# Scores of two query blocks in one step, query padding on ScalarE, and three small steps later in a hybrid attention layer

## The chip, the cores and the metric

The kernel runs on one core of a Trainium2 chip. The metric is device time in microseconds (us) of one execution. The engines are called by the names of the profile: PE is TensorE, PEld its weight loads, DVE is VectorE, ACT is ScalarE, POOL is GpSimd, SP is SyncE. Each engine takes its own instructions strictly in order; they are tied together by semaphores.

## What is computed

One layer of a streaming encoder, for a prompt of 512 positions and a sample chunk of 64 positions, 1024 features, all in float32. Cut to what matters here:

```
u = rms_norm(h, g_mix_pre)
qa, ka, va, qb, kb, vb = split(u @ w_in)
# mixer A: 8 heads of 64, band of 8 chunks, bias looked up by clipped distance
oa = softmax(qa @ ka.T / 8 + bias, masked) @ va
# mixer B: 8 heads, two softmax maps each (components of 64), values 128 wide
s  = qb[c] @ kb[c].T / 8 - slope[head] * |q_pos - k_pos|       # c = 0, 1
a  = softmax(s[0]) - lam * softmax(s[1])
ob = rms_norm(a @ vb, diff_subln) * (1 - lam0)
mix = (sigmoid(u @ w_gate) halves * (oa @ w_branch_a, ob @ w_branch_b)) @ w_out
h += rms_norm(mix);  h += rms_norm(relu(rms_norm(h) @ w_up)**2 @ w_down);  h += gated projection of p
```

The sample chunk attends to 512 cached keys and to its own 64. New keys and values are outputs as well.

## The kernel before

Everything is laid out with features on the partitions and the 576 positions (512 of the prompt, 64 of the sample) along the columns. Each large projection is a sum of three matmuls per block of the contraction, with weights and inputs split into a high and a low part. ACT makes the high part of a weight piece (`hi_part`, L632), POOL the low part (`lo_part`, L465). PE executes a projection as steps of 6 matmuls, 128x288 each (L1354). Such a step is called a k-step below.

The attention has 12 units, one after the other: 4 of kind A (two heads of mixer A each) and 8 of kind B (one head of mixer B each). While unit u attends, PE computes the three projections of unit u+1 (v, k, q) in 24 k-steps. They are strewn between the attention's steps by the two tables `A_STEPS` and `B_STEPS`: each entry is a step, its argument, and the number of k-steps that PE does ahead of it. `walk` goes through the table on every engine, so that the table also fixes the order in which ACT, DVE and POOL do their share. The units 6 to 9 (counted from 0) run in hardware loops, where the counts of waits are worked out in registers.

The steps are:

- S i: the scores of query block i (128 queries; block 4 is the sample), two matmuls that lie in the two row halves of PE, one for each head or map m. DVE adds the table of biases and takes the row maximum (`bias`, L1043, one for each m). ACT takes the exponential (`expo`, L684, one for each m). The scores go to `score`, two banks of 512 columns, one for each m.
- V4 and K4: four transpositions each, of v and of k. Both go through the same 512 columns, `turn`. ACT copies them out (L714) to `v_tm` and `k_tm`. T, OT, Tail and CK use `turn` as well. PE waits ahead of each such step until the step before it was copied out (`turn_free`).
- C i (only B): DVE combines the two maps (L1094 to L1101). T (i, m): transposition of the probabilities, which ACT copies to `probT` (L708). AV i: values times probabilities, in `outp`, which DVE scales to `o_tm`.
- OT and Tail: transposition of the outputs of the unit before. Ahead of it, for B, the outputs are normalised: ACT squares them (`square_output`, L692), DVE forms the mean (L1124), POOL takes the power (L531), DVE multiplies (`normalise`, L1128).

At the end of each unit DVE also copies the sample's queries of the next unit into `q_pad` (L1003, L1004), two copies of 64x64 behind the scaling of q (L1000). They are read by S 4. At the start of a B unit POOL makes the table of the next unit (L568, 128x640).

The order at the start of an A unit is: two k-steps, S 0, V4, S 1, a k-step, K4, two k-steps, T (0,0). That of a B unit is: V4, two k-steps, S 0, a k-step, K4, C 0, two k-steps, T (0,0), S 1, C 1, a k-step, AV 0. PE waits in S 0 for k and q of the unit (`proj_free`), in S 1 for DVE's bias of S 0, in K4 for ACT's copy of V4.

Of the kernel before, what the change touches and what calls it, by code (L numbers as in the profile page):

```python
# [29 lines left out]
P = 128  # L30
EPS = 1e-6
# [11 lines left out]

A_STEPS = [("S", 0, 2), ("V4", 0, 0), ("S", 1, 0), ("K4", 0, 1), ("T", (0, 0), 2), ("T", (0, 1), 1),
# [4 lines left out]
B_STEPS = [("V4", 0, 0), ("S", 0, 2), ("K4", 0, 1), ("C", 0, 0), ("T", (0, 0), 2), ("S", 1, 0), ("C", 1, 0),  # L49
# [66 lines left out]
def encoder_layer(nc, x_prompt, x_sample, cache_a_k, cache_a_v, cache_b_k, cache_b_v, p_prompt, p_sample,  # L116
# [63 lines left out]
    with ExitStack() as ctx:  # L180
# [280 lines left out]
        def _(pool):  # L461
# [57 lines left out]

            def unit(u, kind, next_kind, par, prev):  # L520
                steps = A_STEPS if kind == "A" else B_STEPS
                turns = turn_base(u, kind)
                cols = ((u + (0 if kind == "A" else -NA)) * P).value()
                outs = out_a if kind == "A" else out_b
                for name, arg, t in walk(steps, prev is not None):
                    if name == "k" and arg % 4 == 3:
                        lo_part((u + 1) * 6 + (arg // 4 + RING))
                    elif name == "V4" and prev == "B":

                        at_least(pool, o_summed, u + (-NA))  # L530
                        pool.tensor_tensor(o_r[:, :], o_ms[:, 1 - par], neg_half[:, :], ALU.pow).then_inc(o_rooted, 1)  # L531
                    elif name == "Tail":

                        at_least_alone(pool, turn_free, turns + (t + 1))
                        for src, dst_p, dst_s in ((k_tm, outs[0], outs[2]), (v_tm, outs[1], outs[3])):
                            pool.dma_start(dst_p[:, bass.ds(cols, P)].rearrange("(j p) n -> p j n", p=P),
                                           src[:, 0:QB - 1]).then_inc(kv_stored, 16)
                            pool.dma_start(dst_s[:, bass.ds(cols, P)], src[0:SMP, QB - 1]).then_inc(kv_stored, 16)
                    elif name == "CK" and next_kind:

                        at_least_alone(pool, turned, turns + (t + 1))
                        c = cak if next_kind == "A" else cbk
                        col = ((u + (1 if next_kind == "A" else 1 - NA)) * P).value()
                        pool.dma_start(ck[:, :].rearrange("p (j n) -> p j n", n=P),
                                       c[:, bass.ds(col, P)].rearrange("(j p) n -> p j n", p=P)).then_inc(ck_loaded, 16)
                if next_kind:

                    at_least_alone(pool, av_done, (u + 1) * QB)
                    c = cav if next_kind == "A" else cbv
                    col = ((u + (1 if next_kind == "A" else 1 - NA)) * P).value()  # L550
                    pool.dma_start(cv[:, :].rearrange("p (j n) -> p j n", n=P),
                                   c[:, bass.ds(col, P)].rearrange("(j p) n -> p j n", p=P)).then_inc(cv_loaded, 16)
# [10 lines left out]
            def b_unit(u, par, next_kind="B", prev="B"):  # L563
                if next_kind:

                    at_least(pool, tab_ready, u)
                    at_least_alone(pool, biased, u * JOBS)
                    pool.tensor_scalar(tab_b[1 - par][:, :], tab_b[par][:, :], 0.5, None, ALU.mult  # L568
                                       ).then_inc(tab_ready, 1)
                unit(u, "B", next_kind, par, prev)  # L570

# [54 lines left out]
        def _(act):  # L626
# [46 lines left out]
            for n in range(2, 6):  # L673
                hi_part(Count(RING + n))

            def unit(u, kind, par, prev):
                steps = A_STEPS if kind == "A" else B_STEPS
# [9 lines left out]

                def square_output(i):

                    np_ = rows(i)  # L690
                    at_least(act, out_free, u * QB + (i + 1))
                    act.activation(o_sq[0:np_, i % 2], o_tm[par][0:np_, i], ACT.Square,  # L692
                                   accum_out=o_ms[0:np_, par, i:i + 1]).then_inc(o_squared, 1)

                for name, arg, t in walk(steps, prev is not None):
                    if name == "AV" and kind == "B" and arg:

                        square_output(arg - 1)
                    if name == "k" and arg % 4 == 3:
                        hi_part((u + 1) * 6 + (arg // 4 + RING))  # L700
                    elif name == "S":
                        for m in range(2 if arg < QB - 1 else 1):
# [6 lines left out]
                    elif name in ("V4", "K4"):  # L709
# [4 lines left out]
                        act.activation(dst[:, 0:QB - 1].rearrange("p j n -> p (j n)"), turn[:, 0:SEQ], ACT.Copy  # L714
                                       ).then_inc(turn_free, 1)
                    elif name == "CK":
                        at_least(act, turned, turns + (t + 1))
# [4 lines left out]
                    elif name == "Tail" and prev is not None:  # L722
                        at_least(act, tail_copied, u)
                        out_hi(u + (-1), prev, turn[:, 2 * P:2 * P + SMP], slice(SEQ, T))
                if kind == "B":
                    square_output(QB - 1)

# [15 lines left out]
            unit(Count(NU - 2), "B", 0, "B")  # L743
            unit(Count(NU - 1), "B", 1, "B")


# [174 lines left out]
        def _(dve):  # L921
# [69 lines left out]
            def projected(u, n, gates=False, pieces=None):  # L991
# [7 lines left out]
                else:  # L999
                    dve.scalar_tensor_tensor(out=halves(dst), in0=acc[b], scalar=0.125, in1=halves(x_row[:, :]),  # L1000
                                             op0=ALU.mult, op1=ALU.mult).then_inc(proj_free[b], 1)
                    at_least(dve, proj_free[b], (u * 3 + (PJ_IN + n - b)).over(2) + 1)
                    dve.tensor_copy(q_pad[par][0:64, 0:SMP], dst[0:64, SEQ:T])  # L1003
                    dve.tensor_copy(q_pad[par][64:P, SMP:2 * SMP], dst[64:P, SEQ:T]).then_inc(q_padded, 1)  # L1004

# [24 lines left out]
            def unit(u, kind, par, prev):  # L1030
# [3 lines left out]
                def bias(i, m):  # L1034

                    n, b = keys(i), i % 2
                    at_least_alone(dve, scored, u * JOBS + (2 * i + m + 1))


                    parts = [(slice(0, P), m, TW - n)] if i < QB - 1 else [(slice(0, SMP), 0, 0), (slice(SMP, P), 1, SMP)]  # L1040
                    for rs, head, first in parts:
                        tab = tab_a[par][rs, head, first:first + n] if kind == "A" else tab_b[par][rs, first:first + n]
                        last = dve.tensor_tensor_reduce(prob[b][m][rs, 0:n], score[rs, 512 * m:512 * m + n], tab,  # L1043
                                                        -1.0, 3e38, ALU.add, ALU.min, neg_max[rs, b, m:m + 1])
# [21 lines left out]
                for name, arg, t in walk(steps, prev is not None):  # L1066
                    if name == "k" and arg % 8 == 7:
                        projected(u + 1, arg // 8, u.const == NU - 1)
                    elif name == "S":
                        if arg == 0:  # L1070
                            at_least(dve, tab_ready, u + int(kind == "A"))
                        for m in range(2 if arg < QB - 1 else 1):
# [15 lines left out]
                    elif name == "C":  # L1088
# [13 lines left out]
                                                 scalar=c_map[0:np_, b:b + 1], in1=prob[b][0][0:np_, 0:n],  # L1102
                                                 op0=ALU.mult, op1=ALU.add).then_inc(combined, 1)
                    elif name == "AV":
                        i, b, np_ = arg, arg % 2, rows(arg)
# [11 lines left out]
                        else:  # L1117
                            at_least(dve, av_done, u * QB + (i + 1))
                            dve.tensor_scalar(o_tm[par][0:np_, i], outp[0:np_, 0:P], r_sum[0:np_, b, 0:1], None,
                                              ALU.mult).then_inc(out_free, 1)  # L1120
                if kind == "B":

                    at_least(dve, o_squared, (u + (1 - NA)) * QB)
                    dve.tensor_scalar(o_ms[:, par], o_ms[:, par], 1.0 / P, EPS, ALU.mult, ALU.add).then_inc(o_summed, 1)  # L1124

# [33 lines left out]


            normalise(Count(NU - 1), 1)
            dve.wait_ge(av_done, NU * QB)
# [171 lines left out]
        def _(pe):  # L1334
# [90 lines left out]
            def unit(u, kind, par, prev):  # L1425
# [4 lines left out]
                def scores(i, m):  # L1430
                    n, h = keys(i), slice(64 * m, 64 * m + 64)

                    at_least_alone(pe, biased, u * JOBS + (2 * i + m - 1 if i else 0))
                    pe.matmul(score[:, 512 * m:512 * m + n], qT[par][h, P * i:P * i + P], kT[par][h, 0:n],  # L1434
                              start=True, stop=True).then_inc(scored, 1)
# [9 lines left out]
                for name, arg, t in walk(steps, prev is not None):  # L1445
# [3 lines left out]
                    if t is not None:  # L1449
                        at_least_alone(pe, turn_free, turns + t)  # L1450
                    if name == "S":
                        if arg == 0:

                            for n in (1, 2):
                                job = u * 3 + (PJ_IN + n)
                                b = job.mod(2)
                                at_least(pe, proj_free[b], (job + (-b)).over(2) + 1)
                        if arg == QB - 1:
# [231 lines left out]
```

## Time and profile before

| | us |
|---|---|
| median of 3 runs | 1174.48 (1174.08 to 1174.96) |
| profiled execution, own time | 1173.4 |
| its span | 1171.8 |
| PE busy in the span | 1141.7 (97%) |
| PEld busy | 1085.8 (93%) |
| DVE / ACT / POOL busy | 482.7 / 426.5 / 504.0 |
| attention, 43 to 450 us: PE busy | 402.77 of 407 |
| mean granted PE clock | 0.993 of 2.4 GHz |

The span is that of the instructions. A busy PE in the table is one that has an instruction in work, not one at its peak, since matmuls overlap. In a timeline a row is a run of like instructions: start, duration, engine, line, operation, what is written and read, count, and in brackets idle time of the engine before it with what ended it. The distance from one row's start to the next row's start says how long PE was held by a step.

### The profile page before, as it was taken

Reading aid. Unit: us, or ns where it says so; the run is one execution under the profiler, and the core shown is the slowest. Engines: PE = TensorE matmul, PEld = TensorE weight load, DVE = VectorE, ACT = ScalarE, POOL = GpSimd, SP = SyncE. Lnnn points to the kernel's source line nnn. Section 1 sums busy time; section 2 is a strip of 40 time slices with the busy share of each in tenths; the row PEclk is TensorE's granted clock in tenths of the full one; section 3 lists DMA queues with packets and bytes.
Section 4 is the critical chain, followed back from the end, with each engine's and each line's share of the span. In section 5 each row is a group of like instructions: output and inputs, shape, how many; then the busy total and the mean of one; then the engine's idle time right before and its main releaser. Section 6 shows DMA issues by size and latency. Waiting matters only on the chain.

```text
span 1171.8 us, 22786 instructions
## 1 busy us (share of the span) xinstructions
PE 1141.7 (97%) x8318; PEld 1085.8 (93%) x8318; DVE 482.7 (41%) x908; ACT 426.5 (36%) x905; POOL 504.0 (43%) x420
## 2 busy tenths in 40 slices
PE   6999999999999999999999899999999999999897
PEld 5888988888888889999999899999999999999897
DVE  3433344555554662112442367214313511442655
ACT  6344444444445444232223353212222221233352
POOL 4533334344543533333445554544434443444641
PEclk9999999999999999999999999999999999999899
DMA  7322222223223222232222212322222222222122
GB/s 218 110 85 90 79 84 70 69 84 93 84 77 88 84 84 64 81 101 81 81 81 82 62 55 74 106 81 81 81 82 86 82 81 81 81 81 86 48 73 81
DMA packets 165097, 98.78 MB, mean 84 GB/s; under 512 B 6393, under 2 KB 160242, under 8 KB 165042
## 3 DMA queue, kind: packets, MB, share of 16 engines
q1 hardware_dynamic: 160114, 83.62, 24.6%
q0 software_dynamic: 4928, 14.42, 3.7%
q8 instruction: 35, 0.57, 0.2%
q14 instruction: 20, 0.16, 0.0%
HBM read 88.57 MB, written 11.02 MB: 85 GB/s over the span
## 4 chain that ended last, share of the span: by engine, by line
PE 91%; DVE 6%; ACT 1%; issue 1%; DMA 1%; SPq 0%; DVEq 0%; ACTq 0%
PE proj L1354 75%; PE turn_out L1516 3%; PE score L1434 3%; PE turn_out L1495 2%; PE turn_out L1511 1%; DVE wide L1220 1%; PE turn_out L1466 1%; PE score L1441 1%; DVE hT L1249 1%; ACT prob L684 1%; DMA x_tm<-x_sample 1%; DVE prob L1043 1%; PE score L1382 1%; PE turn_out L1528 1%; DVE act_lo L1238 1%
## 5 line engine op out<-in xcount | busy, mean ns | idle before, releaser
L465 POOL TENSOR_TENSOR w_lo<-w_raw,w_hi 128x512 fp32r<-128x512 f32 x292 | 394.2, 1353 | 585.8 <-ACT w_hi L632 585.4
L1354 PE MATMUL proj<-act_hi,w_hi 128*128 128x288 f32 x1600 | 362.4, 308 | 8.6 <-DVE act_lo L1238 3.5
L1354 PE MATMUL proj<-act_lo,w_hi 128*128 128x288 f32 x1600 | 344.1, 297 | 0.0
L1354 PE MATMUL proj<-act_hi,w_lo 128*128 128x288 f32 x1600 | 343.4, 296 | 0.0
L632 ACT ACTIVATE w_hi<-w_raw 128x512 fp32r<-128x512 f32 x292 | 182.2, 627 | 378.8 <-PE proj L1354 377.8
L1354 PEld LDWEIGHTS proj<-act_hi,w_hi 128*128 128x128 f32 x1600 | 255.2, 190 | 29.2 <-issue 16.6
L1354 PEld LDWEIGHTS proj<-act_hi,w_lo 128*128 128x128 f32 x1600 | 258.8, 190 | 0.0
L1354 PEld LDWEIGHTS proj<-act_lo,w_hi 128*128 128x128 f32 x1600 | 258.7, 190 | 0.0
L1354 PE MATMUL proj<-mid_hi,w_lo 128*128 128x288 f32 x640 | 137.3, 295 | 0.0
L1354 PE MATMUL proj<-mid_hi,w_hi 128*128 128x288 f32 x640 | 137.3, 295 | 0.0
L1354 PE MATMUL proj<-mid_lo,w_hi 128*128 128x288 f32 x640 | 137.2, 295 | 0.0
L1354 PEld LDWEIGHTS proj<-mid_hi,w_hi 128*128 128x128 f32 x640 | 102.5, 188 | 0.2 <-DVE mid_lo L1277 0.2
L1354 PEld LDWEIGHTS proj<-mid_lo,w_hi 128*128 128x128 f32 x640 | 102.6, 188 | 0.0
L1354 PEld LDWEIGHTS proj<-mid_hi,w_lo 128*128 128x128 f32 x640 | 102.5, 188 | 0.0
L684 ACT ACTIVATE prob<-prob,neg_max 128x128 f32<-128x128 f32 (+4 forms) x108 | 62.6, 580 | 100.8 <-DVE neg_max L1043 100.8
L1296 DVE TENSOR_TENSOR wide<-proj,wide 128x576 f32 x24 | 18.2, 758 | 124.1 <-PE proj L1354 124.1
L708 ACT ACTIVATE probT<-turn_out 128x512 f32<-128x512 f32 (+3 forms) x88 | 37.9, 430 | 46.4 <-PE turn_out L1495 35.8
L1274 DVE SCALAR_TENSOR_TENSOR up_a<-up_t 128x576 f32<-128x576 f32 x32 | 52.3, 1633 | 1.1
L837 ACT ACTIVATE mid_hi<-up_a 128x576 f32 (+1 forms) x32 | 22.0, 687 | 69.9 <-DVE up_a L1274 69.9
L1043 DVE CUSTOM_DVE_ANT_0 prob<-score,tab_b 128x128 f32<-128x128 f32 (+4 forms) x80 | 41.1, 541 | 14.1 <-PE score L1434 10.8
L1516 PE MATMUL turn_out<-v_tm,probT 128*128 128x64 f32 (+1 forms) x320 | 45.1, 280 | 0.1
L1516 PEld LDWEIGHTS turn_out<-v_tm,probT 128*128 128x128 f32 x320 | 39.8, 191 | 5.4 <-ACT probT L708 4.1
(203 smaller groups left out, 1082.9 us busy)
## 6 DMA issues: line engine op xcount, KB each, us to landing
w_raw<-w_in SPq DMA_DIRECT2D x72, 256.0 KB, 2.9
w_raw<-w_up SPq DMA_DIRECT2D x64, 256.0 KB, 2.8
w_raw<-w_down SPq DMA_DIRECT2D x64, 256.0 KB, 2.8
w_raw<-w_gate SPq DMA_DIRECT2D x32, 256.0 KB, 2.7
w_raw<-w_branch_b SPq DMA_DIRECT2D x16, 256.0 KB, 2.9
w_raw<-w_out SPq DMA_DIRECT2D x16, 256.0 KB, 2.8
w_raw<-w_ple_gate SPq DMA_DIRECT2D x16, 256.0 KB, 2.8
out<-k_tm POOLq DMA_DIRECT2D x12, 256.0 KB, 3.7
```

What stands on the lines that cost most here:

```text
L465: pool.tensor_tensor(w_lo[:, slot], w_raw[:, slot], w_hi[:, slot].bitcast(F32), ALU.subtract).then_inc(lo_done, 1)
L632: act.activation(w_hi[:, slot], w_raw[:, slot], ACT.Copy).then_inc(hi_done, 1)
L684: act.activation(prob[b][m][0:np_, 0:n], prob[b][m][0:np_, 0:n], ACT.Exp, scale=-1.0, bias=neg_max[0:np_, b, m:m + 1], accum_out=sums[0:np ...
L708: act.activation(probT[m][0:np_, 0:n], turn[0:np_, 0:n], ACT.Copy).then_inc(turn_free, 1)
L837: act.activation(block_of(mid_hi, n), up_a[:, :], ACT.Copy).then_inc(up_hi, 1)
L1043: last = dve.tensor_tensor_reduce(prob[b][m][rs, 0:n], score[rs, 512 * m:512 * m + n], tab, -1.0, 3e38, ALU.add, ALU.min, neg_max[rs, b, m ...
L1274: dve.scalar_tensor_tensor(out=up_a[:, :], in0=up_t[:, :], scalar=0.0, in1=up_t[:, :], op0=ALU.max, op1=ALU.mult).then_inc(up_ready, 1)
L1296: dve.tensor_tensor(halves(d), acc[b], halves(d), ALU.add).then_inc(proj_free[b], 1)
L1354: last = pe.matmul(out[:, h], w[:, slot, at], x[:, k, HALF * h:HALF * h + HALF], start=(k == 0 and s == 0), stop=(k == blocks - 1 and s == 2))
L1434: pe.matmul(score[:, 512 * m:512 * m + n], qT[par][h, P * i:P * i + P], kT[par][h, 0:n], start=True, stop=True).then_inc(scored, 1)
L1495: last = pe.transpose(turn[:, P * j:P * j + P], prob[i % 2][0 if i == QB - 1 else m][:, P * j:P * j + P], ident[:, :])
L1516: last = pe.matmul(outp[:, c], probT[m][:, P * j:P * j + P], v_tm[:, j, c], start=(j == 0), stop=(j == i))
```

## The change

There is a new step S01 in place of S 0 and S 1. It stands one k-step behind the last AV of the unit before, ahead of V4. Its four matmuls lie side by side in `score`: block 0 in the columns 0 to 127 of each bank, block 1 in the columns 128 to 383. They don't wait for biases in between. DVE begins its four biases when all four are done, and ACT's four exponentials stand in its order ahead of the copies of V4 and K4. One k-step stands between S01 and V4, and one between V4 and K4. The number of k-steps per unit stays 24.

The copies into `q_pad` go from DVE to ACT, and stand behind the copy of K4. For B, the square of the last output block goes from the end of the unit to the place behind the copy of K4 in the next unit, DVE's mean behind its C 0, POOL's power from V4 to AV 0. POOL makes the next table at AV 2, not at the start of the unit.

```diff
-A_STEPS = [("S", 0, 2), ("V4", 0, 0), ("S", 1, 0), ("K4", 0, 1), ("T", (0, 0), 2), ("T", (0, 1), 1),
+A_STEPS = [("S01", 0, 1), ("V4", 0, 1), ("K4", 0, 1), ("T", (0, 0), 2), ("T", (0, 1), 1),
...
 # POOL
-                    elif name == "V4" and prev == "B":
+                    elif name == "AV" and arg == 0 and prev == "B":
                         at_least(pool, o_summed, u + (-NA))
                         pool.tensor_tensor(o_r[:, :], o_ms[:, 1 - par], neg_half[:, :], ALU.pow).then_inc(o_rooted, 1)
+                    elif name == "AV" and arg == 2 and after_av2:
+                        after_av2()
...
 # ACT
+                    elif name == "S01":
+                        for i in range(2):
+                            for m in range(2):
+                                expo(i, m)
...
+                        if name == "K4":
+                            if prev == "B":
+                                square_output(u + (-1), 1 - par, QB - 1)
+                            pad_queries(u, par)
...
-                if kind == "B":
-                    square_output(QB - 1)
...
 # DVE, projected
-                    dve.tensor_copy(q_pad[par][0:64, 0:SMP], dst[0:64, SEQ:T])
-                    dve.tensor_copy(q_pad[par][64:P, SMP:2 * SMP], dst[64:P, SEQ:T]).then_inc(q_padded, 1)
...
 # DVE, bias
-                    at_least_alone(dve, scored, u * JOBS + (2 * i + m + 1))
+                    first_col = 512 * m + (P if i == 1 else 0)
+                    at_least_alone(dve, scored, u * JOBS + (4 if i < 2 else 2 * i + m + 1))
...
+                        if i == 0 and prev == "B":
+                            mean_outputs(u + (-1), 1 - par)
...
 # PE
-                    at_least_alone(pe, biased, u * JOBS + (2 * i + m - 1 if i else 0))
+                    at_least_alone(pe, biased, u * JOBS + (2 * i + m - 1 if i > 1 else 0))
...
+                    if name == "S01":
...
+                        for i in range(2):
+                            scores(i, 0)
+                            scores(i, 1)
```

On PE, at the start of the second B unit (`kT`, `qT`, `vT` are the projected keys, queries and values, `ident` marks a transposition, the groups of three L1354 are k-steps), before:

```order
L1466 MATMUL turn_out<-ident,vT 128x128 x4
L1354 MATMUL proj<-act_hi,w_hi 128x288 x2
L1354 MATMUL proj<-act_hi,w_lo 128x288 x2
L1354 MATMUL proj<-act_lo,w_hi 128x288 x2
L1354 MATMUL proj<-act_hi,w_hi 128x288 x2
L1354 MATMUL proj<-act_hi,w_lo 128x288 x2
L1354 MATMUL proj<-act_lo,w_hi 128x288 x2
L1434 MATMUL score<-kT,qT 128x128 x2
L1354 MATMUL proj<-act_hi,w_hi 128x288 x2
L1354 MATMUL proj<-act_hi,w_lo 128x288 x2
L1354 MATMUL proj<-act_lo,w_hi 128x288 x2
L1466 MATMUL turn_out<-ident,kT 128x128 x4
```

On PE at the same place now, from behind the last AV of the unit before and one k-step:

```order
L1457 MATMUL score<-kT,qT 128x128 x2
L1457 MATMUL score<-kT,qT 128x256 x2
L1376 MATMUL proj<-act_hi,w_hi 128x288 x2
L1376 MATMUL proj<-act_hi,w_lo 128x288 x2
L1376 MATMUL proj<-act_lo,w_hi 128x288 x2
L1492 MATMUL turn_out<-ident,vT 128x128 x4
L1376 MATMUL proj<-act_hi,w_hi 128x288 x2
L1376 MATMUL proj<-act_hi,w_lo 128x288 x2
L1376 MATMUL proj<-act_lo,w_hi 128x288 x2
L1492 MATMUL turn_out<-ident,kT 128x128 x4
```

The scores of both blocks stand ahead of V4, and K4 follows V4 with one k-step in between, not three and the scores.

On ACT, at the start of the same unit (`prob` are the probabilities, `o_sq` the squares of the outputs), before:

```order
L692 ACTIVATE o_sq,o_ms<-o_tm 64x128
L714 ACTIVATE v_tm<-turn_out 128x512
L684 ACTIVATE prob,sums<-prob,neg_max 128x128 x2
L714 ACTIVATE k_tm<-turn_out 128x512
L632 ACTIVATE w_hi<-w_raw 128x512
L708 ACTIVATE probT<-turn_out 128x128
L684 ACTIVATE prob,sums<-prob,neg_max 128x256 x2
```

On ACT at the same place now:

```order
L701 ACTIVATE prob,sums<-prob,neg_max 128x128 x2
L701 ACTIVATE prob,sums<-prob,neg_max 128x256 x2
L728 ACTIVATE v_tm<-turn_out 128x512
L728 ACTIVATE k_tm<-turn_out 128x512
L682 ACTIVATE o_sq,o_ms<-o_tm 64x128
L690 ACTIVATE q_pad<-qT 64x64
L691 ACTIVATE q_pad<-qT 64x64
L634 ACTIVATE w_hi<-w_raw 128x512
L722 ACTIVATE probT<-turn_out 128x128
```

All four exponentials stand ahead of the copy of V4, and the square and the padding stand between the copy of K4 and the first copy of probabilities.

## Rows read from the trace of the kernel before

**Rows 1.** Windows: stretch, length, busy us of PE, PEld, DVE, ACT, POOL; clock.

```profile
43.00:450.00 407.00, 402.77 (x2872) 354.17 (x2871) 198.21 (x582) 189.23 (x517) 168.01 (x166) 1.00 0.27 82
```

**Rows 2.** Timeline of PE, start of the third A unit.

```profile
112.24 0.53 PE L1354 MATMUL proj<-act_hi,w_hi 128*128 128x288 f32 x2
...
114.02 0.49 PE L1434 MATMUL score<-kT,qT 64*128 64x128 f32 x4
114.44 0.66 PE L1466 MATMUL turn_out<-ident,vT 128*128 128x128 f32 x4
...
115.84 0.53 PE L1354 MATMUL proj<-act_hi,w_hi 128*128 128x288 f32 x2
...
116.75 0.60 PE L1466 MATMUL turn_out<-ident,kT 128*128 128x128 f32 x4
117.10 0.51 PE L1354 MATMUL proj<-act_hi,w_hi 128*128 128x288 f32 x2
...
118.78 0.27 PE L1495 MATMUL turn_out<-ident,prob 128*128 128x128 f32 x1
```

**Rows 3.** Timeline of ACT, same stretch.

```profile
114.99 0.40 ACT L684 ACTIVATE prob<-prob,neg_max 128x128 f32<-128x128 f32 x1 [3.25 <-DVE neg_max L1043]
...
115.77 0.58 ACT L714 ACTIVATE v_tm<-turn_out 128x512 f32<-128x512 f32 x1
116.25 0.50 ACT L684 ACTIVATE prob<-prob,neg_max 128x256 f32<-128x256 f32 x1
...
116.74 0.50 ACT L684 ACTIVATE prob<-prob,neg_max 128x256 f32<-128x256 f32 x1
...
117.38 0.60 ACT L714 ACTIVATE k_tm<-turn_out 128x512 f32<-128x512 f32 x1
118.24 0.63 ACT L632 ACTIVATE w_hi<-w_raw 128x512 fp32r<-128x512 f32 x1 [0.26 <-PE proj L1354]
```

**Rows 4.** Timeline of DVE, same stretch.

```profile
111.84 1.30 DVE L1003 COPY q_pad<-qT 64x64 f32<-64x64 f32 x1
...
114.65 0.29 DVE L1043 CUSTOM_DVE_ANT_0 prob<-score,tab_a 128x128 f32<-128x128 f32 x1 [0.50 <-PE score L1434]
```

**Rows 5.** Timeline of PE, starts of the first three B units.

```profile
183.24 0.66 PE L1466 MATMUL turn_out<-ident,vT 128*128 128x128 f32 x4
...
190.49 0.38 PE L1516 MATMUL turn_out<-v_tm,probT 128*128 128x128 f32 x2
...
219.41 0.66 PE L1466 MATMUL turn_out<-ident,kT 128*128 128x128 f32 x4 [0.31 <-ACT v_tm L714]
...
221.70 0.70 PE L1434 MATMUL score<-kT,qT 64*128 64x256 f32 x4
222.33 0.53 PE L1354 MATMUL proj<-act_hi,w_hi 128*128 128x288 f32 x2
...
248.46 0.66 PE L1466 MATMUL turn_out<-ident,vT 128*128 128x128 f32 x4
...
256.64 0.38 PE L1516 MATMUL turn_out<-v_tm,probT 128*128 128x128 f32 x2
```

**Rows 6.** Timeline of ACT, second B unit.

```profile
218.47 0.31 ACT L692 ACTIVATE o_sq<-o_tm 64x128 f32<-64x128 f32 x1 [3.25 <-DVE o_tm L1063]
...
218.78 0.57 ACT L714 ACTIVATE v_tm<-turn_out 128x512 f32<-128x512 f32 x1
```

**Rows 7.** Timeline of DVE, second and third B unit.

```profile
222.43 0.42 DVE L1043 CUSTOM_DVE_ANT_0 prob<-score,tab_b 128x256 f32<-128x256 f32 x1 [1.28 <-PE score L1434]
...
251.12 0.34 DVE L1063 SCALAR_TENSOR_TENSOR o_tm<-o_second,neg_lam,o_tm 64x128 f32<-64x128 f32 x1
```

**Rows 8.** Timeline of PE, first A unit.

```profile
44.84 0.91 PE L1434 MATMUL score<-kT,qT 64*128 64x256 f32 x4 [0.68 <-DVE neg_max L1043]
```

**Rows 9.** Timeline of POOL, third B unit.

```profile
250.06 1.85 POOL L568 TENSOR_SCALAR tab_b<-tab_b 128x640 f32<-128x640 f32 x1
```

**Rows 10.** Groups of ACT by form, 43 to 450 us: count, busy us, mean ns, idle before.

```profile
L732 ACT ACTIVATE oa_hi<-turn_out 128x64 fp32r<-128x64 f32 x4 | 0.8, 204 | 0.6 <-DVE k_tm L1080 0.6
```

More of the change, by code:

```diff
@@ L48 @@
            ("AV", 4, 2)]
-B_STEPS = [("V4", 0, 0), ("S", 0, 2), ("K4", 0, 1), ("C", 0, 0), ("T", (0, 0), 2), ("S", 1, 0), ("C", 1, 0),
+B_STEPS = [("S01", 0, 1), ("V4", 0, 1), ("K4", 0, 1), ("C", 0, 0), ("T", (0, 0), 2), ("C", 1, 0),
            ("AV", 0, 1), ("S", 2, 1), ("T", (1, 0), 2), ("OT", 0, 1), ("S", 3, 0), ("C", 2, 2), ("Tail", 0, 1),
@@ L518, in _, with unit @@
             finish_table(1)
-            def unit(u, kind, next_kind, par, prev):
+            def unit(u, kind, next_kind, par, prev, after_av2=None):
                 steps = A_STEPS if kind == "A" else B_STEPS
@@ L563, in b_unit, with next_table @@
             def b_unit(u, par, next_kind="B", prev="B"):
-                if next_kind:
+                def next_table():
                     at_least(pool, tab_ready, u)
@@ L569, in b_unit @@
                                        ).then_inc(tab_ready, 1)
-                unit(u, "B", next_kind, par, prev)
+                unit(u, "B", next_kind, par, prev, after_av2=next_table if next_kind else None)
             b_unit(Count(NA), 0, prev="A")
@@ L674, in _, with square_output, pad_queries @@
                 hi_part(Count(RING + n))
+            def square_output(u, par, i):
+                np_ = rows(i)
+                at_least(act, out_free, u * QB + (i + 1))
+                act.activation(o_sq[0:np_, i % 2], o_tm[par][0:np_, i], ACT.Square,
+                               accum_out=o_ms[0:np_, par, i:i + 1]).then_inc(o_squared, 1)
+            def pad_queries(u, par):
+                job = u * 3 + (PJ_IN + 2)
+                b = job.mod(2)
+                at_least(act, proj_free[b], (job + (-b)).over(2) + 1)
+                act.activation(q_pad[par][0:64, 0:SMP], qT[par][0:64, SEQ:T], ACT.Copy)
+                act.activation(q_pad[par][64:P, SMP:2 * SMP], qT[par][64:P, SEQ:T], ACT.Copy).then_inc(q_padded, 1)
             def unit(u, kind, par, prev):
@@ L686, in expo @@
                                    accum_out=sums[0:np_, b, m:m + 1]).then_inc(exped, 1)
[L688 to L693, printed above, removed]
                 for name, arg, t in walk(steps, prev is not None):
                     if name == "AV" and kind == "B" and arg:
-                        square_output(arg - 1)
+                        square_output(u, par, arg - 1)
                     if name == "k" and arg % 4 == 3:
                         hi_part((u + 1) * 6 + (arg // 4 + RING))
+                    elif name == "S01":
+                        for i in range(2):
+                            for m in range(2):
+                                expo(i, m)
                     elif name == "S":
@@ L744, in _ @@
             unit(Count(NU - 1), "B", 1, "B")
+            square_output(Count(NU - 1), 1, QB - 1)
             def gate(n, p):
@@ L1001, in projected @@
                                              op0=ALU.mult, op1=ALU.mult).then_inc(proj_free[b], 1)
-                    at_least(dve, proj_free[b], (u * 3 + (PJ_IN + n - b)).over(2) + 1)
-                    dve.tensor_copy(q_pad[par][0:64, 0:SMP], dst[0:64, SEQ:T])
-                    dve.tensor_copy(q_pad[par][64:P, SMP:2 * SMP], dst[64:P, SEQ:T]).then_inc(q_padded, 1)
             for n in range(2):
@@ L1042, in bias @@
                         tab = tab_a[par][rs, head, first:first + n] if kind == "A" else tab_b[par][rs, first:first + n]
-                        last = dve.tensor_tensor_reduce(prob[b][m][rs, 0:n], score[rs, 512 * m:512 * m + n], tab,
+                        last = dve.tensor_tensor_reduce(prob[b][m][rs, 0:n], score[rs, first_col:first_col + n], tab,
                                                         -1.0, 3e38, ALU.add, ALU.min, neg_max[rs, b, m:m + 1])
@@ L1068, in unit @@
                         projected(u + 1, arg // 8, u.const == NU - 1)
+                    elif name == "S01":
+                        at_least(dve, tab_ready, u + int(kind == "A"))
+                        for i in range(2):
+                            for m in range(2):
+                                bias(i, m)
                     elif name == "S":
-                        if arg == 0:
-                            at_least(dve, tab_ready, u + int(kind == "A"))
                         for m in range(2 if arg < QB - 1 else 1):
@@ L1120, in unit, with mean_outputs @@
                                               ALU.mult).then_inc(out_free, 1)
-                if kind == "B":
-                    at_least(dve, o_squared, (u + (1 - NA)) * QB)
-                    dve.tensor_scalar(o_ms[:, par], o_ms[:, par], 1.0 / P, EPS, ALU.mult, ALU.add).then_inc(o_summed, 1)
+            def mean_outputs(u, par):
+                at_least(dve, o_squared, (u + (1 - NA)) * QB)
+                dve.tensor_scalar(o_ms[:, par], o_ms[:, par], 1.0 / P, EPS, ALU.mult, ALU.add).then_inc(o_summed, 1)
             def normalise(u, par):
@@ L1158, in gate @@
                                   ).then_inc(proj_free[b], 1)
+            mean_outputs(Count(NU - 1), 1)
             normalise(Count(NU - 1), 1)
@@ L1431, in scores @@
                     n, h = keys(i), slice(64 * m, 64 * m + 64)
-                    at_least_alone(pe, biased, u * JOBS + (2 * i + m - 1 if i else 0))
-                    pe.matmul(score[:, 512 * m:512 * m + n], qT[par][h, P * i:P * i + P], kT[par][h, 0:n],
+                    first_col = 512 * m + (P if i == 1 else 0)
+                    at_least_alone(pe, biased, u * JOBS + (2 * i + m - 1 if i > 1 else 0))
+                    pe.matmul(score[:, first_col:first_col + n], qT[par][h, P * i:P * i + P], kT[par][h, 0:n],
                               start=True, stop=True).then_inc(scored, 1)
@@ L1450, in unit @@
                         at_least_alone(pe, turn_free, turns + t)
[L1451 to L1457, printed above, removed]
+                    if name == "S01":
+                        for n in (1, 2):
+                            job = u * 3 + (PJ_IN + n)
+                            b = job.mod(2)
+                            at_least(pe, proj_free[b], (job + (-b)).over(2) + 1)
+                        for i in range(2):
+                            scores(i, 0)
+                            scores(i, 1)
+                    elif name == "S":
                         if arg == QB - 1:
```

## The prediction

> **What bounds the kernel now.** I read the windows first. In the attention, the only stage whose code changes, PE is busy for 402.77 of 407 us, while DVE and ACT are busy for less than half of it and POOL for about two fifths [rows 1]. So the other engines cost time only where PE stands still for them, and moving work from DVE to ACT pays only through such places. Idle time of PE in the whole stage is 4.2 us, and that caps what shorter waits can give; beyond it there is only time that PE loses at the seams between kinds of matmuls. I then read the timeline of PE unit by unit, from start to start, with ACT and DVE beside it. In an A unit PE runs from the last AV of the unit before to the k-steps behind K4 in 4.86 us (112.24 to 117.10) [rows 2], without a wait that the view names, except in the first unit, where S 1 waits 0.68 us for DVE's bias [rows 8]. In a B unit the stretch from V4 to the first AV takes 7.25 us in the first unit and 8.18 us in the third [rows 5]. Over the eight units it is 7.58 us in the mean, of which these two are the shortest and the longest. Most of the surplus over 7.25 us is what PE waits for: K4 for ACT's copy of V4, which stands behind the last square, behind DVE's tail of the unit, behind the copies into the padding [rows 4 to 6].
>
> **What the change saves on PE.** I price the new order first as though nothing waited. A pair of scores holds PE for 0.42 us with 128 columns (114.02 to 114.44) [rows 2] and for 0.63 us with 256 (221.70 to 222.33) [rows 5]; S01 is 1.05 us. A lone k-step behind scores is 0.91 us (115.84 to 116.75), and I take the same behind V4. The k-step ahead of S01 I take at 0.98, an estimate: 0.91, and most of the 0.10 by which two k-steps ahead of scores (1.78, from 112.24 to 114.02) exceed two ahead of a transposition (1.68, from 117.10 to 118.78). A transposition of four blocks between k-steps is 0.35 (116.75 to 117.10) [rows 2]. So from the last AV to the k-steps behind K4: 0.98 + 1.05 + 0.91 + 0.35 + 0.91 + 0.35 = 4.55 us, against 4.86 in an A unit: 0.31 saved, four times 1.24. The first unit also loses its 0.68. In a B unit 1.68 for two k-steps and 0.91 for T (0,0) and the next one follow: 4.55 + 1.68 + 0.91 = 7.14 against the mean 7.58, 0.44 saved, eight times 3.5. In all 5.4 us.
>
> **The new wait.** K4 transposes into the columns that V4 used, so PE must wait until ACT has copied V4 out. Until now two exponentials stood ahead of that copy in an A unit and none in a B unit; now there are four, and they can't begin before the last of the four score matmuls and a bias. From the start of S01: the second pair starts at 0.42. A bias starts 0.73 behind the start of its pair (221.70 to 222.43) [rows 5, 7], thus at 1.15. The first exponential starts 0.34 behind the start of its bias (114.65 to 114.99) [rows 3, 4], at 1.49. Two exponentials of 128 columns take 0.78 (114.99 to 115.77), two of 256 take 2 x 0.49 (116.25 to 116.74) [rows 3]; the copy of V4 starts at 3.25. It takes 0.58, and PE resumes 0.06 behind its end (219.35 to 219.41) [rows 5, 6], at 3.89. PE is at K4 at 1.05 + 0.91 + 0.35 + 0.91 = 3.22. The wait is 0.67 us, in each of the 12 units. DVE's three later biases (0.29 and 0.42 each) stay ahead of the exponentials. Queued behind the wait on PE is all that follows: k-steps, T (0,0), AV 0. No other engine makes it up, since PE is the one that sets the end. Bounds: 0.5, if the bias starts as soon behind the last pair as it does behind a 128-column pair (0.63, 114.02 to 114.65), with the remaining exponentials a little closer; 0.9, if a loop's register work delays bias, copy and resumption by 0.1 each.
>
> **The rest.** Behind the copy of K4, ACT now has the last square (0.31) [rows 6], two paddings, the high part of a weight piece (0.63) [rows 3], and only then the copy of T (0,0) that AV 0 waits for. ACT has no padding in the trace before. The nearest row on that engine and width is 0.20 us [rows 10]; the far end is the 1.30 us of the copy on DVE [rows 4]. I take 0.20 because it is the same engine. Then the chain from K4's start is 0.63 to the copy (116.75 to 117.38), 0.60, 0.31, 0.40, 0.63 = 2.57, and about 0.3 more for the copy of T (0,0): 2.87. PE is at AV 0 at 0.35 + 1.68 + 0.91 = 2.94. The cover is just there; in the loop units I expect 0.1 to 0.3 us of waiting. I put 0.7 us for it in all, and 0.4 us for the later resumption of K4 there. An A unit has no square and so 0.3 us more cover.
>
> DVE is rid of the two copies. It only gains slack, because its biases wait for PE's scores anyway; without them its tail of a B unit ends ahead of the first bias of S01. The mean behind C 0 makes DVE wait for the square, with C 1 queued behind it, which T (1,0) needs, but only four k-steps, AV 0 and S 2 later. POOL's power then follows a low part and is still ahead of OT. The table (1.85 us) [rows 9] moves into a stretch where POOL is idle, with S 4, AV 3 and AV 4 still ahead of its reader. All this I cost at nothing.
>
> **Sum.** -5.4 + 12 x 0.67 + 0.7 + 0.4 = +3.7 us. Against the profiled execution's own 1173.4 that is 1177.1. The median of the runs is 1.1 above that execution, so I predict **1178.2 us**. In the wait w the sum is 12w - 4.3.
>
> **A rule against the change.** The end of a B unit shows a DVE instruction with two SBUF inputs that runs its usual 0.34 us (251.12) inside POOL's 1.85 us for the table (250.06 to 251.91) [rows 7, 9]. So moving the table beside the combination C 3 should cost nothing. The Trainium skill ("SBUF — State Buffer", Who interferes with whom) says that a DVE instruction with two SBUF inputs contends with a GpSimd instruction that reads SBUF; by it C 3 could be held up. The row speaks against it for this table, and the rival below keeps a small chance.
>
> **The rivals.**
> - *Faster: K4's wait stays below a quarter of a microsecond.* The mechanism is that ACT has copied V4 out about when PE gets there, so that only the savings at the seams are left. Without any wait the sum is -4.3, or 1170.2. The point is w = 0.36 for no change, and 0.16 for faster by 0.2%. For it speaks that PE has two k-steps and V4 to do meanwhile, 2.17 us; against it that ACT alone has 1.76 us of exponentials and 0.58 of copy in order, which is more before any latency is counted. 9%.
> - *No change: the wait is 0.2 to 0.55.* The exponentials and the latencies pack closer than their rows, or the seams save more than I took. About 1174.5 to 1176.8. 20%.
> - *Forecast*: w from 0.55 to 0.95, 1176.8 to about 1182. 62%.
> - *Slower still by ACT's queue behind K4.* If a padding takes 0.5 us and not 0.2, AV 0 waits 0.6 more in 8 units: +4.8 and 1183. 5%.
> - *Slower still by the table.* If C 3 is blocked by it, T (3,0) waits for up to 1.85 us in up to seven units. With half of these hit, +6.5 and 1184.7. 4%.
>
> **How the numbers follow.** About 0.2% (2.3 us) is what a measurement can tell from no change. Slower is 62 + 5 + 4 = 71%, the same 20%, faster 9%. The range leaves out the faster case and the two slow tails: 1174.6 to 1182. Its low end is w = 0.37, its high end w = 0.9 with another 0.25 us in each of the four loop units.
>
> **What would show it.** In the timeline after: four score matmuls within 1.05 us; a PE idle of 0.6 to 0.8 us ahead of each of 12 K4, released by ACT's copy of V4; no wait any more at S 1 of the first unit; the distance from the last AV to AV 0 of a B unit at 7.8 us. If K4 starts 3.2 us behind S01, the wait is not there and I am wrong by its whole price. If the wait is there and the time is still no longer, the seams or waits further on saved more than I gave them.

## The result and the profile after

The changed kernel takes **1177.80 us** in the median (1176.77 to 1181.86), the kernel before, run beside it, 1174.28 (1172.14 to 1175.10). The ratio is 1.0040 with a 95% interval of 1.0029 to 1.0052: 3.5 us slower, where 1178.2 was predicted. The profiled execution of after took 1177.61 us (before 1173.4).

The window over the attention, in after (stretch, length, busy us of PE, PEld, DVE, ACT, POOL, clock), stands against [rows 1]:

```profile
43.00:450.00 407.00, 394.33 (x2835) 347.21 (x2836) 174.90 (x551) 189.03 (x533) 166.18 (x164) 1.00 0.27 81
```

DVE is busy for 23 us less in the stretch (198.21 to 174.90). Some 20 of them are the two copies of padding, which took 1.28 and 0.38 us in the mean of 12. Nobody gains by it: PE's idle time in the stretch has grown from 4.2 to 12.7 us. PE's waits name where (line waited at, releaser: total us, times, longest):

```profile
PE turn_out L1492 <- ACT v_tm L728: 9.2, 12, 1.1
...
PE turn_out L1521 <- DVE prob L1119: 0.7, 3, 0.3
```

The first row is the new wait at K4, in all 12 units. The same view of before has the same releaser, with less than a tenth of it:

```profile
PE turn_out L1466 <- ACT v_tm L714: 0.7, 2, 0.4
```

The second row of after is new too: three transpositions T (3,0) that wait for DVE's combination C 3. The wait of 0.68 us at the first S 1 [rows 8] is gone.

Timeline of PE in the third A unit of after (start, duration, engine, line, operation, operands, count, idle before and what ended it), against [rows 2]:

```profile
112.91 0.53 PE L1376 MATMUL proj<-act_hi,w_hi 128*128 128x288 f32 x2
...
113.90 0.93 PE L1457 MATMUL score<-kT,qT 64*128 64x128 f32 x8
114.75 0.53 PE L1376 MATMUL proj<-act_hi,w_hi 128*128 128x288 f32 x2
...
115.65 0.60 PE L1492 MATMUL turn_out<-ident,vT 128*128 128x128 f32 x4
116.01 0.51 PE L1376 MATMUL proj<-act_hi,w_hi 128*128 128x288 f32 x2
...
117.74 0.66 PE L1492 MATMUL turn_out<-ident,kT 128*128 128x128 f32 x4 [0.69 <-ACT v_tm L728]
118.15 0.51 PE L1376 MATMUL proj<-act_hi,w_hi 128*128 128x288 f32 x2
```

S01 takes 0.85 us (113.90 to 114.75), and K4 starts 3.84 us behind the start of S01. From the last AV to the k-steps behind K4 the unit now takes 5.24 us (112.91 to 118.15), not 4.86. ACT in the same stretch, against [rows 3]:

```profile
115.34 0.40 ACT L701 ACTIVATE prob<-prob,neg_max 128x128 f32<-128x128 f32 x1 [2.94 <-DVE neg_max L1058]
...
115.74 0.39 ACT L701 ACTIVATE prob<-prob,neg_max 128x128 f32<-128x128 f32 x1
...
116.13 0.49 ACT L701 ACTIVATE prob<-prob,neg_max 128x256 f32<-128x256 f32 x1
...
116.62 0.49 ACT L701 ACTIVATE prob<-prob,neg_max 128x256 f32<-128x256 f32 x1
...
117.11 0.57 ACT L728 ACTIVATE v_tm<-turn_out 128x512 f32<-128x512 f32 x1
118.43 0.60 ACT L728 ACTIVATE k_tm<-turn_out 128x512 f32<-128x512 f32 x1 [0.74 <-PE turn_out L1492]
118.92 0.24 ACT L690 ACTIVATE q_pad<-qT 64x64 f32<-64x64 f32 x1
119.18 0.25 ACT L691 ACTIVATE q_pad<-qT 64x64 f32<-64x64 f32 x1
```

This is the chain of the prediction link by link: four exponentials without a gap, the copy of V4 3.21 us behind S01, its end at 117.68, PE 0.06 later. V4 itself was done long before, since PE had already started the next k-step at 116.01.

A B unit shows the same. PE, second B unit of after, against [rows 5]:

```profile
218.07 0.53 PE L1376 MATMUL proj<-act_hi,w_hi 128*128 128x288 f32 x2
...
219.06 0.93 PE L1457 MATMUL score<-kT,qT 64*128 64x128 f32 x8
...
222.90 0.65 PE L1492 MATMUL turn_out<-ident,kT 128*128 128x128 f32 x4 [0.70 <-ACT v_tm L728]
...
225.90 0.38 PE L1542 MATMUL turn_out<-v_tm,probT 128*128 128x128 f32 x2
```

From the last AV to AV 0: 7.83 us (218.07 to 225.90), where 7.8 was predicted. In the four units that run in the loops K4 starts later still, 3.93 to 4.28 us behind the start of S01. The longest of the 12 waits is there, in the fourth B unit:

```profile
289.92 0.63 PE L1492 MATMUL turn_out<-ident,kT 128*128 128x128 f32 x4 [1.13 <-ACT v_tm L728]
```

For the experiments one more number is read from PE's timeline: the length of a unit, from its predecessor's AV 4 to its own. For after the three A units behind the first give 35.85, 35.85 and 35.95 us (before 35.50 each), and the eight B units together 266.72 (before 262.60).

### The profile page after: what moved, and what is told of

It reads as the page before. It is cut to its first block, busy times and chain, and to the rows that moved or that the text cites. A ratio compares the mean times of both kernels' runs of the same rounds, so it can differ in the third digit from the quotient of the medians.

```text
span 1176.0 us, 22766 instructions
## 1 busy us (share of the span) xinstructions
PE 1136.8 (97%) x8318; PEld 1082.2 (92%) x8318; DVE 460.9 (39%) x884; ACT 429.7 (37%) x929; POOL 504.7 (43%) x420
## 4 chain that ended last, share of the span: by engine, by line
PE 88%; DVE 6%; ACT 3%; issue 2%; DMA 1%; SPq 0%; ACTq 0%; DVEq 0%
PE proj L1376 74%; PE turn_out L1542 3%; PE score L1457 3%; ACT prob L701 2%; PE turn_out L1521 2%; PE turn_out L1537 1%; DVE wide L1242 1%; DVE prob L1058 1%; DVE hT L1271 1%; DMA x_tm<-x_sample 1%; PE turn_out L1492 1%; PE score L1464 1%; PE turn_out L1554 1%; PE score L1404 1%; DVE c_map L1114 1%
```

## The experiments

Theory K says that the loss is K4's wait for ACT's copy of V4. Rival R says that it comes from the steps that were moved (table, square, mean, power, padding).

**V4 copied earlier.** Only ACT's order is changed:

```diff
 # ACT, S01
-                        for i in range(2):
-                            for m in range(2):
-                                expo(i, m)
+                        for m in range(2):
+                            expo(0, m)
 # ACT, behind the copy of V4
+                        if name == "V4":
+                            for m in range(2):
+                                expo(1, m)
```

> The changed kernel, but ACT copies V4 out between the two exponentials of block 0 and the two of block 1, not behind all four. PE's order is the same. Theory K (K4's wait for ACT's copy is the whole loss): the copy of V4 can end some 2.85 us behind the start of S01, PE gets to K4 at 2.99, so the wait of about 0.9 us goes in all 12 units, about -10 us; a part comes back at AV 0, because the square, the paddings and the copy of T (0,0) come behind the later exponentials and the copy of K4: 1 to 2 us. About 1168.5 (1167 to 1171). Rival R (the loss comes from the moved steps: square, mean, power, padding, table): K4's wait may go, but PE then waits further on, 1177 +- 1.

Measured: 1169.02 us; 0.9960 of the kernel before (0.9947 to 0.9974). So ACT's order alone turns a loss of 3.5 us into a gain of about 5. PE and ACT in the second B unit of this run, and its row of the waits:

```profile
214.80 0.93 PE L1459 MATMUL score<-kT,qT 64*128 64x128 f32 x8
...
216.91 0.51 PE L1378 MATMUL proj<-act_hi,w_hi 128*128 128x288 f32 x2
...
217.84 0.66 PE L1494 MATMUL turn_out<-ident,kT 128*128 128x128 f32 x4
...
217.19 0.60 ACT L727 ACTIVATE v_tm<-turn_out 128x512 f32<-128x512 f32 x1
217.69 0.50 ACT L701 ACTIVATE prob<-prob,neg_max 128x256 f32<-128x256 f32 x1
...
PE turn_out L1494 <- ACT v_tm L727: 0.2, 1, 0.2
```

K4 now comes 0.93 us behind the start of its k-step, 3.04 behind the start of S01 (214.80), without a wait. In the loop units it comes 3.21 to 3.30 us behind S01. The A units fall to 35.06 us (0.79 less than after), the B units to 260.77 in all (5.95 less). Theory K holds, R falls.

**S01 without the moves.** The kernel before, with the step tables and the scores of after; padding, square, mean, power and table at their old places:

```diff
-B_STEPS = [("V4", 0, 0), ("S", 0, 2), ("K4", 0, 1), ("C", 0, 0), ...
+B_STEPS = [("S01", 0, 1), ("V4", 0, 1), ("K4", 0, 1), ("C", 0, 0), ...
```

> The kernel before with the step S01 alone: padding stays on DVE, square, mean, power and table stay at their old places. Theory K: K4 still waits for ACT's copy behind four exponentials; the A units as in the changed kernel, the B units worse, since DVE's biases stand behind its tail and the two copies of 1.30 us, and the exponentials behind the square: about 1.5 us more in seven B units, 1187 (1183 to 1190). Rival R (the moved steps are the loss): without them the seams that S01 saves are a gain, 1174 or less.

Measured: 1189.46 us, 1.0132 (1.0117 to 1.0148), near the end of the expected range. The wait at K4 has doubled, and in two units it is followed by a lower clock of PE. The row of the waits, PE in the second and the fifth B unit, and windows in the second, the third and the fifth (the number behind the counts of POOL is the granted clock):

```profile
PE turn_out L1478 <- ACT v_tm L718: 19.1, 12, 2.6
...
225.83 1.07 PE L1478 MATMUL turn_out<-ident,kT 128*128 128x128 f32 x4 [2.19 <-ACT v_tm L718]
226.55 0.83 PE L1362 MATMUL proj<-act_hi,w_hi 128*128 128x288 f32 x2
227.18 0.68 PE L1362 MATMUL proj<-act_hi,w_lo 128*128 128x288 f32 x2
...
333.35 0.63 PE L1478 MATMUL turn_out<-ident,kT 128*128 128x128 f32 x4 [2.37 <-ACT v_tm L718]
...
225.50:227.00 1.50, 1.17 (x6) 1.18 (x7) 0.77 (x3) 0.34 (x2) 0.00 (x0) 0.64 0.02 5
227.00:229.50 2.50, 2.50 (x13) 2.50 (x13) 0.00 (x0) 1.16 (x2) 0.36 (x1) 0.53 0.00 0
...
264.00:266.00 2.00, 2.00 (x10) 1.99 (x10) 0.00 (x0) 0.58 (x2) 1.27 (x1) 0.50 0.00 0
...
333.20:335.20 2.00, 1.85 (x15) 1.88 (x16) 0.53 (x2) 0.99 (x3) 0.00 (x0) 1.00 0.00 0
```

Behind the idle time of 2.19 us PE gets about half its clock, the level of 1.2 GHz, for some three microseconds: a row of two matmuls takes 0.68 us and not 0.42. The same follows the 2.58 us of idle time in the third B unit, but not the 2.37 us in the fifth. An estimate from PE's rows up to AV 0: the two units lose some 3 us by it. The wait at K4 itself is 9.9 us longer than in after. The moves are what keeps S01 affordable in the B units.

**The moves without S01.** The kernel before with padding on ACT and square, mean, power and table later; scores and step tables as before.

> The kernel before with the moves alone: padding on ACT, square, mean, power and table later; the scores of blocks 0 and 1 stay apart, at their old places. Theory K: the old waits at K4 in the B units, which stood behind DVE's padding and the square, go (up to 2 us), and C 3 beside the later table costs about 1 us: 1172 to 1174. Rival R (the moved steps are the loss): 1177 or more.

Measured: 1171.01 us, 0.9983 (0.9973 to 0.9994), a microsecond under the expected range: I had left out the 0.7 us that goes at the first S 1. No wait for a copy of V4 is left. The moves alone are a gain, so R falls a second time.

**The padding alone.**

```diff
 # ACT, behind the copy of K4
+                        if name == "K4":
+                            pad_queries(u, par)
...
 # DVE
...
-                    dve.tensor_copy(q_pad[par][0:64, 0:SMP], dst[0:64, SEQ:T])
-                    dve.tensor_copy(q_pad[par][64:P, SMP:2 * SMP], dst[64:P, SEQ:T]).then_inc(q_padded, 1)
```

> The kernel before with one move alone: the two copies of the padding go from DVE to ACT, behind the copy of K4. Square, mean, power and table stay at their old places, and the scores apart. The moves together gave 1171.0, of which the late table takes about 1.2. Theory P (the padding is what held up DVE's tail, and with it the last square and the copy of V4): the waits at K4 and at S 1 of the first unit go, 1170 to 1171. Rival Q (the square ahead of V4's copy is what makes K4 wait): only the wait of 0.7 in the first unit goes, 1173.5.

Measured: 1171.15 us, 0.9971 (0.9958 to 0.9983). All the waits of PE that the view names in the attention of this run:

```profile
PE turn_out L1535 <- ACT probT L716: 1.1, 4, 0.3
PE turn_out L1502 <- issue: 0.8, 4, 0.3
```

Theory P holds: with the copies off DVE, its tail, the square behind it and the copy of V4 come early enough, though the square still stands ahead of that copy. Of the moves, the padding carries the gain. The eight B units take 259.89 us here and 261.22 with all the moves; the 1.33 us in between are about what the late table costs (below). The moved square, mean and power add nothing that these runs can tell.

**One k-step more ahead of K4.** In both tables:

```diff
-("K4", 0, 1), ("T", (0, 0), 2)
+("K4", 0, 2), ("T", (0, 0), 1)
```

(in B_STEPS with C 0 between the two).

> The changed kernel with one k-step moved from ahead of T (0,0) to ahead of K4, so that two k-steps stand between V4 and K4 and one between K4 and T (0,0). Nothing else moves. Theory K: PE gets to K4 about 0.9 us later, when ACT has copied V4 out; the wait falls to about 0.05 us in 12 units, about -9.5 us, of which T (0,0) gives back nothing or little, as ACT's copy of K4 starts 0.6 us behind K4 and one k-step is 0.9 us long: 1168 to 1170. Rival R (another cause): the time stays at 1177 +- 1, and PE idles at another place.

Measured: 1171.70 us, 0.9977 (0.9968 to 0.9987). The wait is gone except for 0.3 us in one unit, as K says, but the time is 1.7 us above the range I gave. I had said that T (0,0) would give back little. PE and ACT in the fourth B unit, the one with that wait:

```profile
285.21 0.63 PE L1492 MATMUL turn_out<-ident,kT 128*128 128x128 f32 x4 [0.34 <-ACT v_tm L728]
...
286.82 0.30 PE L1521 MATMUL turn_out<-ident,prob 128*128 128x128 f32 x1 [0.19 <-issue]
...
285.88 0.60 ACT L728 ACTIVATE k_tm<-turn_out 128x512 f32<-128x512 f32 x1 [0.29 <-PE turn_out L1492]
```

K4 still starts when ACT lets it; the gain is the k-step that now fits into the wait. Part of it goes again at T (0,0), which needs K4 copied out and has one k-step ahead of it. In the A units and the straight B units T (0,0) starts some 0.1 us behind the end of that copy, and 0.1 us is lost (a k-step of 0.96, not 0.88). In the loop units it starts 0.34 us behind (286.48 to 286.82), and the k-step ahead takes 1.22. The view puts that to "issue" and not to ACT, so the copy alone doesn't account for it; what does, was not tried.

**The table back at the start of the unit.**

```diff
-                unit(u, "B", next_kind, par, prev, after_av2=next_table if next_kind else None)
+                if next_kind:
+                    next_table()
+                unit(u, "B", next_kind, par, prev)
```

> The changed kernel with POOL's table back at the start of the unit. In the changed kernel T (3,0) of three B units waits 0.4 us more than before, since the combination C 3 takes 1.19 us beside the table (0.75 before). Theory: the table causes it; C 3 falls back to 0.75 us, the three waits go, about -1.2 us: 1176.6. Rival: C 3 is slow for another reason (DVE's new order), and the time stays at 1177.8 with the waits at T (3,0) as they are.

Measured: 1177.53 us, 1.0031 (1.0021 to 1.0041). That is 0.3 us less than after, with intervals that overlap; the time doesn't settle it. The trace does. DVE and POOL ahead of T (3,0) in the second B unit, in before, then in after, then in this run:

```profile
237.25 1.96 DVE L1096 SCALAR_TENSOR_TENSOR c_map<-sums,r_sum,neg_lam 128x1 f32<-128x1 f32 x1
239.24 0.75 DVE L1101 SCALAR_TENSOR_TENSOR prob<-prob,c_map 128x512 f32<-128x512 f32 x1
```

```profile
239.79 1.92 DVE L1114 SCALAR_TENSOR_TENSOR c_map<-sums,r_sum,neg_lam 128x1 f32<-128x1 f32 x1
241.75 1.19 DVE L1119 SCALAR_TENSOR_TENSOR prob<-prob,c_map 128x512 f32<-128x512 f32 x1
...
240.41 1.28 POOL L465 TENSOR_TENSOR w_lo<-w_raw,w_hi 128x512 fp32r<-128x512 f32 x1
241.66 1.84 POOL L569 TENSOR_SCALAR tab_b<-tab_b 128x640 f32<-128x640 f32 x1
...
243.09 0.63 PE L1521 MATMUL turn_out<-ident,prob 128*128 128x128 f32 x4 [0.23 <-DVE prob L1119]
```

```profile
238.22 1.96 DVE L1116 SCALAR_TENSOR_TENSOR c_map<-sums,r_sum,neg_lam 128x1 f32<-128x1 f32 x1
240.22 0.75 DVE L1121 SCALAR_TENSOR_TENSOR prob<-prob,c_map 128x512 f32<-128x512 f32 x1
```

In this unit C 3 takes 1.19 us where the table starts 0.09 us ahead of it, and 0.75 without the table. In this run no wait of T (3,0) for DVE is left among PE's waits, and the B units are 1.57 us shorter than in after (265.15). So the table causes the three waits at T (3,0).

**Both early: V4's copy and the table.**

> Both: ACT copies V4 between the exponentials of block 0 and of block 1, and POOL's table is back at the start of the unit. If the two losses are apart from each other, their gains add: 1169.0 - 1.2 = 1167.8. If the table at the start of the unit now collides with something there (DVE's biases of S01, the power), 1169 or more.

Measured: 1166.26 us, 0.9930 (0.9916 to 0.9943). The median is 1.5 us under the sum I gave, but its five runs lie between 1165.42 and 1170.12. The traces show the gains adding: the eight B units take 259.34 us, 1.43 less than with V4's copy early alone, where the early table alone won 1.57. This is the fastest of the kernels by its median, 8 us under before.

**And the padding later still.**

```diff
 # ACT, T
+                        if arg == (0, 1 if kind == "A" else 0):
+                            if prev == "B":
+                                square_output(u + (-1), 1 - par, QB - 1)
+                            pad_queries(u, par)
```

with these lines taken from behind the copy of K4.

> As the run with V4's copy and the table early, but ACT does the square and the padding behind the copy of T (0,0) (in A units of T (0,1)), no longer ahead of it. In the run with the early copy of V4, AV 0 of seven B units was held 0.24 us and not 0.14. If the square and the padding hold up the copy of T (0,0), that 0.1 goes, 7 x 0.1 = 0.7 us less than the run with both: 1167.1. If they don't, no difference.

Measured: 1168.13 us, 0.9945 (0.9931 to 0.9958). PE's timeline has AV 0 at 0.14 us in all eight units again and the B units at 258.48 us, against 259.34 in the run before, so the square and the padding did hold up the copy of T (0,0). The times don't show that 0.9 us: the two intervals overlap, and which of the two kernels is faster stays open.

## Why the prediction was right, step by step

The forecast's mechanism and place are what happened, and the end of the chain came out almost to the digit. Five terms were off. S01 was priced 0.19 us too long, which the wait took up; AV 0 (0.5 too much) and the loop units (0.4 too little) nearly cancel; the first unit was 0.2 better than predicted; and the table, put at nothing, cost 1.2.

| step | predicted, us | traces |
|---|---|---|
| S01 on PE | 1.05 | 0.86 |
| start of S01 to K4's start | 3.89 | 3.84 (loop units 3.93 to 4.28) |
| PE ready for K4 behind S01 | 3.22 | 3.04 (first experiment) |
| wait w | 0.67 | 0.80 |
| an A unit, net | +0.36 | +0.35, +0.35, +0.45 |
| first unit | -0.32 | about -0.5 |
| AV 0 behind ACT's queue, in all | 0.7 | about 0.2 |
| later K4 in the four loop units, in all | 0.4 | about 0.8 |
| T (3,0) behind the table, in all | 0 | about 1.2 |
| eight B units | +2.9 | +4.1 (266.72 - 262.60) |
| sum | +3.7 | about +4.8 |

The figure of the first unit is 32.58 - 32.26 us from its first scores on, less the one k-step of about 0.8 us that now stands behind them. The sum of the traces (1.15 - 0.5 + 4.1) is above the 4.2 us by which the profiled executions differ and the 3.5 of the medians. The rest lies outside this stretch. The first scores start at 43.08 us in before and at 43.09 in after, though one k-step less stands ahead of them; in the experiments they start at 42.06 to 44.53. From the last AV 4 to the end it is 727.4 us in before, 726.0 in after and 725.5 to 728.6 in the experiments, and there the change moves nothing but DVE's mean of the last unit. I take both for differences between runs, which was not tested. So it is partly luck that the difference of the medians, 3.5 us, comes out 0.2 us from the forecast's 3.7.

In the list of rivals one reading of the sum was wrong. By 12w - 4.3 a wait of 0.2 us gives 1172.6, not the 1174.5 at which I let "no change" begin; 1174.5 belongs to a wait of 0.36.

**S01 was mis-sized.** I added a pair of 128 columns (0.42) to one of 256 (0.63). But the score steps of one block take 0.42, 0.63, 0.85 and 1.06 us with 128, 256, 384 and 512 columns: 0.21 per 128 columns, and 0.21 once. S01 has 384 columns in all and takes what a step of 384 takes, in before 0.84 to 0.85 us from such a row to the next:

```profile
86.01 0.92 PE L1434 MATMUL score<-kT,qT 64*128 64x384 f32 x4
86.85 0.54 PE L1354 MATMUL proj<-act_hi,w_hi 128*128 128x288 f32 x2
```

Two steps merged pay that 0.21 once, not twice. The rows for it were there before; I read two of them and added.

**The wait grew by what PE saved.** ACT sets K4's start. Each tenth that PE is faster ahead of K4 is a tenth more of waiting, until the wait is gone. That is why an error of 0.19 in S01 moved the time by almost nothing, and why the net of the A units is nearly exact. The first experiment shows the other side: without the wait the seams are worth 0.44 us in an A unit (35.50 - 35.06), not the 0.31 I took.

**AV 0** waits less than I allowed, 0.05 to 0.08 us in the four loop units. There K4 is late by more instead: 0.09, 0.44, 0.09 and 0.21 us behind the 3.84 of the other B units, where I had allowed 0.1 in each. Why the fourth B unit loses most was not tried. The paddings take 0.24 and 0.25 us each, near the 0.20 that I chose of the two ends.

**"All this I cost at nothing" failed for the table.** Row 251.12 [rows 7] starts 1.06 us behind the start of the table [rows 9], and says nothing of an earlier start. In four other units of before the same instruction starts 0.54 to 0.56 us behind the table and still takes its 0.34. Two places in after show what happens earlier still: at 241.75, 0.09 us behind the table's start, C 3 loses 0.44 us; in the first B unit `c_map` is held instead, and ends 0.76 us behind the start of the table:

```profile
206.42 2.40 DVE L1114 SCALAR_TENSOR_TENSOR c_map<-sums,r_sum,neg_lam 128x1 f32<-128x1 f32 x1
208.86 0.75 DVE L1119 SCALAR_TENSOR_TENSOR prob<-prob,c_map 128x512 f32<-128x512 f32 x1
...
206.81 1.28 POOL L465 TENSOR_TENSOR w_lo<-w_raw,w_hi 128x512 fp32r<-128x512 f32 x1
208.06 1.85 POOL L569 TENSOR_SCALAR tab_b<-tab_b 128x640 f32<-128x640 f32 x1
```

C 3 itself, starting 0.80 us behind the table's start, then takes its usual 0.75 inside it. The Trainium skill ("SBUF — State Buffer", Who interferes with whom) has the rule that I weighed and set aside: a DVE instruction with two SBUF inputs contends with a GpSimd instruction that reads SBUF. It was right that the two collide. The Trainium skill adds ("SBUF — State Buffer", Summary: rules for kernel authors) that the second one to issue is blocked until the first finishes. That doesn't fit the table: C 3 lost 0.44 us and not the table's 1.85. The small rival of the table thus came true at about a fifth of its price, 1.2 us of 6.5 at T (3,0), and 1.57 with what follows it, by the run with the early table.

## What to carry to other kernels

When a wait is released by a chain on another engine, add up that chain from a common start and compare it with the arrival of the waiting engine; savings ahead of the wait are worth nothing until it is gone. An in-order engine that holds a short copy somebody waits for should do it ahead of longer work that nobody waits for yet: here two exponentials moved behind one copy are worth 9 us. A row that shows two instructions side by side without loss is evidence only for that part of the overlap.

## What the runs showed of the hardware

- Two pairs of score matmuls in the two row halves of PE, one after the other with 128 and 256 columns, take 0.86 us; apart they take 0.42 and 0.63.
- In the run with S01 alone PE was idle for 2.19 us in the second B unit and then got about half the clock (0.53 granted at 227.0 to 229.5 us) from the end of the wait (225.83) on, though it was busy in all of that window. After 2.58 us of idle time in the third B unit the rows slow down 1.3 us behind the end of the wait (262.19), with 0.50 granted at 264.0 to 266.0 us. After 2.37 us in the fifth the clock stayed at 1.00 (333.2 to 335.2 us). So the length of the wait alone didn't decide it; what did was not tried. The idle times of up to 1.1 us in the changed kernel left the mean clock of the attention at 1.00.
- `c_map`, one column wide, takes 0.22 us when POOL does nothing (221.69 us in after), and 1.77 to 2.40 us when it starts 0.4 to 0.7 us ahead of POOL's low part of a weight piece. In before and in after alike it ends within 0.03 us of that low part (241.71 and 241.69 in the rows above), except in the first B unit of after, where it ends 0.76 us behind the start of the table. What ends the hold in the middle of the table wasn't tried.
